# Layer 1's output projection as seven block products instead of eight

**Profile.** One profiled execution on the slowest core, in us unless ns is written; L12 is line 12 of the kernel. 1 busy time (PEld: TensorE's weight loads), 2 busy tenths in 40 slices (PEclk: granted clock), 3 DMA queues, 4 the chain that ended last, 5 costly groups with the idle time before them and its releaser, 6 DMA issues.

```text
span 807.3 us, 11753 instructions
## 1 busy us (share of the span) xinstructions
PE 801.4 (99%) x4342; PEld 688.7 (85%) x4342; DVE 626.7 (78%) x1079; ACT 352.4 (44%) x756; POOL 193.6 (24%) x194
## 2 busy tenths in 40 slices
PE   9999999999999999999999999999999999999998
PEld 7888888888888888888888888888889988999986
DVE  4998888788743577884669788987688678599998
ACT  4374465654312256432545554442134122455580
POOL 2212111112321121122334445554250213000000
PEclk9999999999999999999999999999999999999999
DMA  7336744455144232226968676686835534866562
GB/s 243 90 94 234 236 156 157 153 171 173 53 158 131 79 99 84 79 80 152 174 143 161 145 147 148 143 170 141 198 113 182 176 106 133 235 183 187 180 204 79
DMA packets 132863, 120.48 MB, mean 149 GB/s; under 512 B 4749, under 2 KB 100550, under 8 KB 132806
## 3 DMA queue, kind: packets, MB, share of 16 engines
q1 hardware_dynamic: 124326, 102.94, 41.7%
q0 software_dynamic: 8448, 16.78, 12.7%
q10 hardware_dynamic: 32, 0.01, 0.0%
HBM read 117.62 MB, written 35.65 MB: 190 GB/s over the span
## 4 chain that ended last, share of the span: by engine, by line
PE 91%; DVE 6%; issue 1%; ACT 1%; DVEq 0%; ACTq 0%
PE proj L1921 23%; PE proj L1923 23%; PE proj L1922 23%; PE bank_t L1937 3%; PE bank_o L2014 2%; DVE x L1625 1%; PE score L1922 1%; PE score L1923 1%; PE score L1921 1%; DVE w_lo L1273 1%; PE score L2085 1%; PE score L2084 1%; PE score L2000 1%; PE score L1999 1%; PE bank_o L2103 1%
## 5 line engine op out<-in xcount | busy, mean ns | idle before, releaser
L1273 DVE TENSOR_TENSOR w_lo<-w_raw,w_hi 128x1024 fp32r<-128x1024 f32 x151 | 191.6, 1271 | 49.8 <-POOL w_hi L773 41.5
L773 POOL TENSOR_SCALAR w_hi<-w_raw 128x1024 fp32r<-128x1024 f32 x101 | 117.3, 1161 | 415.7 <-DMA w_raw<-in_w_in_dram 317.4
L1921 PE MATMUL proj<-xt_hi,w_hi 128*128 128x512 f32 (+1 forms) x448 | 171.1, 382 | 0.0
L1923 PE MATMUL proj<-xt_hi,w_lo 128*128 128x512 f32 (+1 forms) x448 | 168.1, 375 | 0.0
L1922 PE MATMUL proj<-xt_lo,w_hi 128*128 128x512 f32 (+1 forms) x448 | 167.8, 375 | 0.0
L1923 PEld LDWEIGHTS proj<-xt_hi,w_lo 128*128 128x128 f32 x448 | 84.4, 188 | 15.6
L1922 PEld LDWEIGHTS proj<-xt_lo,w_hi 128*128 128x128 f32 x448 | 84.5, 189 | 14.1
L1921 PEld LDWEIGHTS proj<-xt_hi,w_hi 128*128 128x128 f32 x448 | 84.5, 189 | 14.0
L1921 PE MATMUL proj<-w_hi,xt_hi 128*128 128x512 f32 x152 | 60.6, 399 | 0.2 <-ACT prob L1024 0.2
L1923 PE MATMUL proj<-w_hi,xt_lo 128*128 128x512 f32 x152 | 59.5, 391 | 0.0
L1922 PE MATMUL proj<-w_lo,xt_hi 128*128 128x512 f32 x152 | 59.4, 391 | 0.0
(11 more groups left out here) (487 smaller groups left out, 1877.5 us busy)
## 6 DMA issues: line engine op xcount, KB each, us to landing
w_raw<-in_w_in_dram SPq DMA_DIRECT2D x79, 512.0 KB, 3.9
w_sums<-in_w_in_dram SPq DMA_DIRECT2D x8, 1024.0 KB, 6.3
w_sums<-w_sums POOLq DMA_DIRECT2D x8, 1024.0 KB, 9.3
w_raw<-w_sums SPq DMA_DIRECT2D x16, 512.0 KB, 3.9
w_raw<-w_sums SPq DMA_DIRECT2D x32, 256.0 KB, 3.3
w_raw<-in_w_out_dram SPq DMA_DIRECT2D x14, 512.0 KB, 3.4
w_raw<-in_w_in_dram SPq DMA_DIRECT2D x26, 256.0 KB, 3.4
w_sums<-in_w_attn_out_dram SPq DMA_DIRECT2D x4, 1024.0 KB, 6.2
```

The lines of the kernel that those rows point to most:

```text
L773: pool.tensor_scalar(hi, raw, 1.0, 1.0, ALU.mult, ALU.mult).then_inc(hi_done, 1)
L1273: dve.tensor_tensor(lo, raw, hi.bitcast(F32), ALU.subtract).then_inc(w_split, 1)
L1921: pe.matmul(out, left[0], right[0], start=first, stop=False)
L1923: return pe.matmul(out, left[1], right[0], start=False, stop=last)
```

**Timings so far.**

| | us |
|---|---|
| time, median of 3 (808.99 to 809.45) | 809.33 |
| the profiled execution's own time | 809.24 |
| its span | 807.3 |
| TensorE busy | 801.4 (99%) |
| VectorE busy | 626.7 (78%) |
| GpSimd busy | 193.6 (24%) |
| VectorE, low part of a piece (L1273), mean | 1.27 |
| GpSimd, high part of a piece (L773), mean | 1.16 |
| VectorE, one bank added to x1 (L1418), median | 0.69 |
| GpSimd, a difference of 128x1024 (L817, L820, L823, L826) | 2.4 to 3.3 |
| granted TensorE clock, mean | 1.00 |

**Reference program.**

```python
def first_block(x, norm_w, w_in, ..., w_out):
    ...
        mixed = jnp.concatenate([oa * jax.nn.silu(ga), orr * jax.nn.silu(gr)], axis=-1)
        x = x + jnp.einsum('bse,ed->bsd', mixed, w_out[l])
    return x
...
def reference(...):
    x = first_block(...)
    return second_block(x, ...)
```

**Patch.** The 512x1024 by 1024x1024 product is cut into 2x2 blocks (256 tokens, 512 rows of the weight, 512 columns), and seven products of blocks or sums of blocks replace the eight. Each product takes two pieces and 24 multiplications, 168 in all. Four sums of weight blocks are made in DRAM during earlier stages: four copies of 1 MB more on the queue of weight pieces and four accumulating DMAs more from GpSimd. GpSimd rounds the pieces as before, at a rewritten schedule, and makes one difference of the left operand; VectorE makes three sums, ScalarE their high parts and VectorE their low parts. A product is not combined by separate additions: TensorE goes on accumulating in a bank that VectorE has read and added to (or subtracted from) `x1`, so that a later read takes the sum of the products so far. That makes 14 reads of a bank instead of eight. Six ring slots serve this stage instead of four.

```diff
 (A11, A12, A22, S1, S2, S3, S4) = range(7)
+O_ORDER = [A11, S3, A12, S2, A22, S1, S4]
...
+ROUNDED_AT.update({O_FIRST - 4: [O_FIRST - 1, O_FIRST], O_FIRST - 3: [O_FIRST + 1], O_FIRST - 2: [O_FIRST + 2], O_FIRST - 1: [O_FIRST + 3, O_FIRST + 4],
+                   O_FIRST: [], O_FIRST + 1: [O_FIRST + 5], O_FIRST + 2: []})
...
-COPY_AT = range(4 * U_RQK, 4 * U_O0)
-GROUP_ORDER = [ATTENDED, 0, 1, 2]
-GATHER_ORDER = [(g, step) for pair in ((ATTENDED, 0), (1, 2))
+COPY_AT = range(4 * U_RQK - 4, 4 * U_O0)
...
+SUM_AT = [4 * U_RQK + 1 + 2 * step for step in range(4)] + [4 * U_Z0 + O_EXTRA + 3 + 2 * i for i in range(len(GATHER_ORDER) - 4)]
...
-X_AGAIN_AT = range(4 * U_O0 + 3, 4 * U_O0 + 7)
+WIN_FIRST = start_of(U_Z0) + 5
+X_AGAIN_AT = [O_FIRST + 4, O_FIRST + 4, O_FIRST + 6, O_FIRST + 6]
+X_AGAIN_ORDER = [(1, 1), (0, 0), (0, 1), (1, 0)]
...
+MIXED_HI_AT = ((O_FIRST - 1, 0), (O_FIRST + 2, 0), (O_FIRST + 2, 1), (O_FIRST + 4, 0))
+MIXED_SUM_AT = ((O_FIRST + 1, 1), (O_FIRST + 1, 1), (O_FIRST + 3, 0))
+MIXED_LOW_AT = ((O_FIRST - 1, 1), (O_FIRST + 2, 1), (O_FIRST + 3, 1), (O_FIRST + 5, 0))
...
+        w_hi4 = sb("w_hi4", [P, 2, D], F32R, stack=mixing)
+        landing4 = ExitStack()
+        w_raw4 = sb("w_raw4", [P, 2, D], stack=landing4)
+        landing4.close()
+        w_lo4 = sb("w_lo4", [P, 2, D], F32R, stack=mixing)
...
+        mixed_sums = [t[:, 0:6, :].rearrange("p a (b s) -> p (a b) s", b=2) for t in (xt_hi, xt_lo)]
...
+        def left_of_mixed(product):
+
+            if product in (A11, A12, A22):
+                return [quarter(t, *{A11: (0, 0), A12: (0, 1), A22: (1, 1)}[product]) for t in (mix_hi, mix_lo)]
+            return sum_of_mixed(product)
...
+        def mixed_bank(product, s):
+
+            if product == A12:
+                return score[:, s, :]
+            return proj[:, s + (2 if product in (S3, A22) else 0), :]
...
+                if n == O_FIRST - 2:
+                    pool.wait_ge(kr_done, 2 * RET_HEADS - 1)
+                    pool.wait_ge(t_free, T_USE[("F", 3)] + 1)
+                    pool.tensor_tensor(mixed_difference, quarter(gT, 0, 0), quarter(gT, 1, 0), ALU.subtract).then_inc(mixed_apart, 1)
...
+            def round_mixed_sum(i):
+
+                product = (S3, S2, S1, S4)[i]
+                if i == 0:
+                    act.wait_ge(mixed_apart, 1)
+                else:
+                    act.wait_ge(mixed_summed, (2, 1, 3)[i - 1])
+                    act.wait_ge(piece_done, O_FIRST)
+                act.activation(sum_of_mixed(product)[0], raw_mixed(product), ACT.Copy).then_inc(mixed_sum_hi, 1)
...
-                    elif u in (U_O0, U_O1):
-                        h = u - U_O0
-                        if j == 0:
-                            dve.wait_ge(x_again[h], 32)
-                        wait_tile(dve, u, j)
-                        xh = x1[:, j, h * 512:(h + 1) * 512]
-                        dve.tensor_tensor(xh, b, xh, ALU.add).then_inc(evacuated[j], 1)
...
+            def take_mixed(i, s):
+
+                product = O_ORDER[i]
+                row, col, before = {A11: (0, 0, None), A12: (0, 0, A11), S2: (1, 0, None), A22: (1, 0, S2),
+                                    S3: (1, 1, None), S1: (1, 1, S3), S4: (0, 1, None)}[product]
+                x = x1[:, 2 * row + s, col * 512:(col + 1) * 512]
+                if before is None:
+                    dve.wait_ge(x_again[X_AGAIN_ORDER.index((col, row))], 16)
+                else:
+                    dve.wait_ge(mixed_taken, mixed_added(before, s))
+                wait_mixed_tile(dve, i, s)
+                dve.tensor_tensor(x, x, mixed_bank(product, s), ALU.subtract if product in (S3, S1, S4) else ALU.add).then_inc(mixed_taken, 1)
+
+            def sum_mixed(i):
+
+                x11, x12, x21, x22 = (quarter(gT, row, col) for row in range(2) for col in range(2))
+                if i == 0:
+                    dve.wait_ge(mixed_apart, 1)
+                    dve.wait_ge(mixed, KC)
+                    dve.tensor_tensor(x22, x22, x21, ALU.subtract).then_inc(mixed_summed, 1)
+                elif i == 1:
+                    dve.wait_ge(mixed_summed, 1)
+                    dve.scalar_tensor_tensor(out=x11, in0=x22, scalar=-1.0, in1=x11, op0=ALU.mult, op1=ALU.subtract).then_inc(mixed_summed, 1)
+                else:
+                    dve.wait_ge(mixed_summed, 2)
+                    dve.scalar_tensor_tensor(out=x12, in0=x12, scalar=-1.0, in1=x11, op0=ALU.mult, op1=ALU.subtract).then_inc(mixed_summed, 1)
+
+            def low_of_mixed_sum(i):
+
+                product = (S3, S2, S1, S4)[i]
+                dve.wait_ge(mixed_sum_hi, i + 1)
+                hi, lo = sum_of_mixed(product)
+                dve.tensor_tensor(lo, raw_mixed(product), hi.bitcast(F32), ALU.subtract).then_inc(mixed_sum_split, 1)
 
...
+            def mixed_product(i):
+
+                product = O_ORDER[i]
+                pieces = [O_FIRST + 2 * i + h for h in range(2)]
+                left = left_of_mixed(product)
+                if product in (S3, S2, S1, S4):
+                    pe.wait_ge(mixed_sum_split, (S3, S2, S1, S4).index(product) + 1)
+                for s in range(2):
+                    if product in (A11, S3):
+                        wait_evacuated(pe, U_GR, s + (2 if product == S3 else 0))
+                    elif product == A12:
+                        pe.wait_ge(kr_free, 2 * RET_HEADS)
+                    else:
+                        pe.wait_ge(mixed_taken, mixed_added({S2: A11, A22: S3, S1: S2, S4: S1}[product], s))
+                    for h in range(2):
+                        if s == 0:
+                            wait_low(pieces[h])
+                        w = [ring_parts(pieces[h], part_of)[0] for part_of in (1, 2)]
+                        for kk in range(2):
+                            k = 2 * h + kk
+                            if s == 0 and product in (A11, A12, A22):
+                                pe.wait_ge(mixed, k + 1 + (0 if product == A11 else 4))
+                            last = products(mixed_bank(product, s), [t[:, k, s * P:(s + 1) * P] for t in left], [t[:, kk, :] for t in w],
+                                            k == 0 and product in (A11, S3, A12), k == 3 and product in (A12, A22, S4), True)
+                        if s:
+                            last.then_inc(piece_done, 1)
+                        elif h:
+                            last.then_inc(mixed_tile, 1)
+                        for kind, m in STEPS[(pieces[s], h)]:
+                            step(kind, m)
...
                         if q == 0 and kk == 0 and u:
-                            pe.wait_ge(evacuated[s], u)
+                            if u == U_KV:
+                                pe.wait_ge(mixed_taken, mixed_added(S4, s) if s < 2 else mixed_added(A22, s - 2))
+                            else:
+                                wait_evacuated(pe, u - 1, s)
```

More of the change, by code:

```diff
@@ L59 @@
 UNITS = U_COUT + KC // 4
-AOUT = 4 * U_COUT
+O_FIRST = 4 * U_O0
+O_PIECES = 7 * 2
+O_END = O_FIRST + O_PIECES
+O_EXTRA = O_PIECES - 8
+AOUT = 4 * U_COUT + O_EXTRA
 OUT_PIECES = 7 * 2
 COUT = AOUT + OUT_PIECES
-GATES = 4 * UNITS + OUT_PIECES
+GATES = 4 * UNITS + OUT_PIECES + O_EXTRA
 (A11, A12, A22, S1, S2, S3, S4) = range(7)
@@ L71 @@
 OUT_ORDER = [A11, A12, A22, S2, S1, S4, S3]
-GROUPS = 4
+O_ORDER = [A11, S3, A12, S2, A22, S1, S4]
+GROUPS = 5
+MIXED = 4
 ATTENDED = 3
@@ L90, with start_of, of_mixed, rounded_by_pool @@
 ROUNDED_AT = {n: [n + SPLIT_AHEAD] for n in range(GATES - SPLIT_AHEAD)}
+ROUNDED_AT.update({O_FIRST - 4: [O_FIRST - 1, O_FIRST], O_FIRST - 3: [O_FIRST + 1], O_FIRST - 2: [O_FIRST + 2], O_FIRST - 1: [O_FIRST + 3, O_FIRST + 4],
+                   O_FIRST: [], O_FIRST + 1: [O_FIRST + 5], O_FIRST + 2: []})
 ROUNDED_AT.update({GATES - 3: [GATES, GATES + 1], GATES - 2: [GATES + 2], GATES - 1: [GATES + 3], GATES: [GATES + 4, GATES + 5]})
-COPY_AT = range(4 * U_RQK, 4 * U_O0)
-GROUP_ORDER = [ATTENDED, 0, 1, 2]
-GATHER_ORDER = [(g, step) for pair in ((ATTENDED, 0), (1, 2))
+COPY_AT = range(4 * U_RQK - 4, 4 * U_O0)
+GROUP_ORDER = [MIXED, ATTENDED, 0, 1, 2]
+GATHER_ORDER = [(MIXED, step) for step in range(4)] + [(g, step) for pair in ((ATTENDED, 0), (1, 2))
                 for g, step in ((pair[0], 0), (pair[0], 1), (pair[1], 0), (pair[1], 1),
                                 (pair[0], 2), (pair[1], 2), (pair[0], 3), (pair[1], 3))]
-SUM_AT = range(4 * U_Z0 + 3, 4 * U_Z0 + 3 + 2 * len(GATHER_ORDER), 2)
-def unit_piece(n):
-    return divmod(n if n < AOUT else n - OUT_PIECES, 4)
+SUM_AT = [4 * U_RQK + 1 + 2 * step for step in range(4)] + [4 * U_Z0 + O_EXTRA + 3 + 2 * i for i in range(len(GATHER_ORDER) - 4)]
+def start_of(u):
+    return 4 * u + (O_EXTRA if u > U_O1 else 0) + (OUT_PIECES if u >= U_COUT else 0)
+def of_mixed(n):
+    return O_FIRST <= n < O_END
+def unit_piece(n):
+    if of_mixed(n):
+        return U_O0, (n - O_FIRST) % 2
```

(119 more changed lines are left out.)

42 lines of the change are left out of this document (21 added, 21 removed).

**Predicted.** The prediction took TensorE to bound the kernel where the change acts. From 809.3 us it took 5.4 us for 24 fewer multiplications and added 0.5 us for VectorE's lag and the last read: 804.4 us, range 803.2 to 807.0.

**Effect.** Change in run time: +0.46%.

The changed kernel takes 813.27 us (median of 5, 811.79 to 814.09) against 809.33 us before: ratio 1.0046, 95% interval 1.0031 to 1.0060. It is 3.9 us slower, where 804.4 us and a range of 803.2 to 807.0 were forecast. The profiled execution took 812.27 us with a span of 810.5 us; the profiled one of before took 3.0 us less, with a span 3.2 us shorter.

The account below looks back on a forecast made before the run.

Parts of the forecast that it names:

- 24 multiplications fewer at 0.226 us are worth 5.4 us, all on the path: In the projection, TensorE drops 24 of 192 multiplications at 0.226 us each, a gain of 5.4 us on the path.
- The weight sums in earlier stages cost nothing on the path: In stages before the projection, DMA and GpSimd make the weight sums off the path, so no time is added.
- VectorE can keep up, and its lag in the first products costs TensorE some tenths: In the projection, VectorE needs 3.9 of 5.4 us per product; early lag costs TensorE some tenths near the fourth product.
- The last read costs another few tenths: At the projection's end, the last bank read delays layer 2's first multiplications, which reuse the banks, by a few tenths.
- Nothing was put down for the clock: In both projection windows TensorE was taken as full at the full clock; no term allowed for a lower clock.
- The slower way: VectorE's lag makes TensorE wait about 2 us before each of four products, 8 us in all, ending at 812; slower: 0.07.

**Why the prediction was wrong.**

The main cause of the measured 813.27 us: TensorE waited for VectorE at two places. In the profiled execution (812.27 us) it waited 3.4 us for the low parts of the fourth product's two pieces and 2.5 us for the last read of a bank, and then ran nine multiplications at half clock (1.7 us more). At the first place VectorE was late because GpSimd's rounding beside it stretched its operations from 1.22 to as much as 2.07 us; at the second because its list and ScalarE's formed a ring, each waiting for the other in turn. With both removed (ScalarE rounding six of the pieces, and four of its squares moved behind the transposes), and the seven products kept, the kernel took 804.74 us, beside 809.18 before.

In the kernel before, the two engines take turns in this stage: GpSimd rounds a piece, then VectorE, which has waited for it, splits it.

```profile
227.60 1.05 POOL L773 TENSOR_SCALAR w_hi<-w_raw 128x1024 fp32r<-128x1024 f32 x1 [2.81 <-DMA w_raw<-in_w_out_dram]
228.68 1.23 DVE L1273 TENSOR_TENSOR w_lo<-w_raw,w_hi 128x1024 fp32r<-128x1024 f32 x1 [0.73 <-POOL w_hi L773]
```

The steps of the prediction, one by one:

- *24 multiplications fewer at 0.226 us are worth 5.4 us, all on the path.* Borne out: with both causes removed the kernel was 4.4 us faster than before, with 0.9 us of waits left.
- *The weight sums in earlier stages cost nothing on the path.* The traces show none ahead of the projection: it began 0.3 to 0.8 us earlier than before in all six traces with the sums (at 223.28 us in the changed kernel's, against 223.87). Why it began earlier was not followed.
- *VectorE can keep up, and its lag in the first products costs TensorE some tenths.* This step failed: the wait was 3.4 us. It took durations of the kernel before, 1.27 us for a low part, in which the two engines take turns in this stage. Once VectorE lags and pieces come at twice the rate, GpSimd works on later pieces meanwhile, VectorE's operations that start beside it are stretched, and the lag grows: from 226 to 260 us a low part took 1.23 us on average before and 1.52 us after. The volume was sized well: with ScalarE rounding six pieces and VectorE's list unchanged, the wait was 0.3 us. Moving three of VectorE's operations later within its list removed that wait but brought one of 1.1 us, or of 2.6 us with the squares moved too.
- *The last read costs another few tenths.* This term was mis-sized: 2.5 us of wait. Each read of a bank was followed in the lists by a square on ScalarE, behind it the transposes' high part, then VectorE's low part, then the split of a weight piece, and only then the next read. The lap took 3.85 us (reads at 263.39, 267.23 and 271.08 us), against about 3.2 us of TensorE for half a product with its transposes. With the four squares moved behind the high parts alone, the wait was 0.4 us and the kernel took 808.08 us, beside 808.87 before.
- *Nothing was put down for the clock.* The wait of 2.5 us had a price of its own: the nine multiplications behind it, most of them 0.43 us apart, took 1.7 us more. In the run with only the squares moved the low clock appeared behind the 2.0 us wait at the fourth product (0.70 from 244 to 249 us).
- *The slower way: VectorE lags, TensorE waits some 2 us at each of four products, 812 us.* In kind this was near what happened: VectorE lagged and TensorE waited, at two places instead of four. That 812 lies near the measured 813.27 us is partly luck, as there were 5.9 us of waits and not 8, and the low clock, which it did not have, made up most of the rest; it named neither the stretched operations nor the ring. The chance of 0.07 was too low for a stage in which VectorE's work was counted at 23 us in 16.

**What to carry to other kernels.**

Where a change fills a second engine, its operations have to be priced beside the neighbours that will then run at the same time, not as they lasted when the engines took turns. An engine that takes its list in order is read as a ring with the others: if a lap through the lists takes longer than the work it feeds (3.85 against 3.2 us here), the loss grows with each lap. Changing the order on the full engine moved the wait here; giving six operations of about 1 us to an engine with room (ScalarE, busy for 10.6 of 28 us) removed it.

**What was not expected of the hardware.**

In the changed kernel's trace, VectorE's subtraction of 128x1024 with both inputs in SBUF took up to 2.05 us beside GpSimd instead of 1.22, and GpSimd's rounding 1.75 us (three in 5.26 us) instead of 1.05, while VectorE's reads of a bank, with one input in PSUM, stayed at 0.67 to 0.68 us. Where ScalarE rounded instead (1.04 to 1.07 us), VectorE's took 1.22 us. And a wait of TensorE can be dearer than its length: behind waits of 2.0 to 2.9 us some seven to nine multiplications came about 0.43 us apart, in most traces at once and, with only the squares moved, after five at 0.23 to 0.34 us. This did not follow every wait: the 2.3 us wait at the fourth product in the changed kernel's trace was followed by steps of 0.23 us. Nor did it follow in every execution of one program: with the squares and three of VectorE's operations moved, three of ten executions kept a mean clock of 1.000 and took about 1.8 us less than the rest.
